# Routing stage of a decoder trunk: GpSimd makes one half of the one-hots in every third row of tokens

## Chip, cores and metric

The kernel runs on one NeuronCore of one Trainium2 chip. Five engines work side by side: TensorE (PE, matmuls), VectorE (DVE), ScalarE (ACT), GpSimd (POOL) and SyncE (SP, which here only issues DMAs). The metric is device time in microseconds (us) of one execution; lower is better.

## What is computed, cut to what matters here

One layer of a hybrid decoder trunk is computed for 1024 prompt tokens and 64 sample tokens: gated delta net and state-space mixer, cross attention to a memory, then a retrieval feed-forward layer ("PEER") and a final norm. The change lies in the feed-forward layer. Each token has 8 heads; each head scores two sets of 128 keys, takes the top 16 sums, and so picks 16 of 128 x 128 experts with a softmax gate:

```python
s_top, i_top = lax.top_k(s, PEER_TOPK)              # two halves of keys
cand_s = s_top[:, :, 0, :, None] + s_top[:, :, 1, None, :]
best_s, pos = lax.top_k(cand_s, PEER_TOPK)          # 16 pairs per head
gate = jax.nn.softmax(best_s, axis=-1)
act = gelu(einsum('thkd,td->thk', peer_u[idx], tb))
return einsum('thk,thkd->td', gate * act, peer_v[idx])
```

The kernel treats the first 3 tiles of 128 tokens by gathering expert rows. For the other 704 tokens it builds, per token, a dense 128 x 128 matrix of gates (first key by second key) and runs all experts densely. That matrix is a product of one-hots: for a token with 128 picks (8 heads x 16), a 128 x 128 one-hot matrix of the first keys times a one-hot matrix of the second keys weighted with the gates.

## The kernel before

The stages run one after the other, each closed by a barrier over all engines: opening, delta net, state-space mixer, output product, attention, queries, `route` (L2114), `experts`, final norm. The change is in `route` alone.

`route` has a prelude, in which VectorE finds the picks of the first tiles, and then six dense tiles: five of 128 tokens (a loop, `Fori(0, DENSE)`) and a last one of 64. A row `w` is 4 tokens (`PICK`), so a full tile has 32 rows and the last one 16, 176 rows in all. Partitions are the 128 picks of a token. Per row:

- VectorE (`make_onehots`, L2356) writes one tile `E[w % 4]` of 128 x 2 x 4 x 128 float32: for both halves of the keys and 4 tokens it compares the constant row `iota` (in SBUF) with the pick's key number, `pickT`, which lies in PSUM bank 4. One instruction makes all 1024 elements. Before it, VectorE waits for `gmm` (L2354): the product of row w - 4 has left this ring slot.
- GpSimd (`weight`, L2266) waits for `onehots` of the row and multiplies the second half (512 elements) in place with the gates `gateT`, and signals `weighted`.
- TensorE (`products`, L2215) waits for `weighted` and for a free PSUM bank (3 banks, `gout`), and makes 4 products, one per token; it signals `gmm`.
- ScalarE (`take_gates`, L2248) copies the 512 gates of the row from PSUM into the tile `G` (two halves of 64 tokens), and SP stores each half with one DMA (L2179).

Between tiles VectorE runs `search_sums` (L2297 to L2342) for the next tile: top-16 search, decoding of the positions, two sets of key terms (L2325). It begins with four additions of two operands in SBUF (L2297, two of L2300, L2303). Before it overwrites the first set of terms it waits for `turned` (L2333), i.e. until TensorE has, behind the tile's products, transposed the next tile's terms into bank 4 (`turn_picks`, L2205, and L2208 for the gates). ScalarE then copies the transposed gates to SBUF (`take_picks`, L2240) and signals `gateT_ready`, for which VectorE and GpSimd wait before row 0. The last tile of 64 tokens has no search in front of it.

The order on each engine is the program's order; all waits are semaphores.

Of the kernel before, what the change touches and what calls it, by code (L numbers as in the profile page):

```python
# [18 lines left out]
ACT = mybir.ActivationFunctionType  # L19
# [5 lines left out]
P = 128  # L25
# [2088 lines left out]
def route(nc, bank, const, d, gd, idx, gate_of, space):  # L2114
# [5 lines left out]
    PH, TK, NK = PHEADS, TOPK, NKEYS  # L2120
    LOW = -3.0e38
    PICK, RING = 4, 4
# [6 lines left out]
    DENSE = LAST - GT  # L2129
    with Phase(nc) as ctx:  # L2130
        def sb(name, shape, dt=F32):
            return ctx.enter_context(nc.sbuf_tensor(f"route_{name}", shape, dt))

        def signal(name, per=1, unit=1, primed=False):
            return Signal(nc, ctx, f"route_{name}", per, unit, primed)
# [5 lines left out]
        iota, wide_ident = sb("iota", [P, NK]), sb("ident_wide", [P, P])  # L2141
# [5 lines left out]
        rank, trial = sb("rank", [P, 2, PH * TK]), sb("rank_trial", [P, 4, PH * TK])  # L2147
        total, blank = sb("total", [P, PH]), sb("blank", [P, 1])
        gate = sb("picked_gates", [P, P])
        gateT = sb("picked_gates_t", [P, P])  # L2150
        pickT = bank[4][:, P:3 * P].rearrange("p (x n) -> p x n", n=P)
        terms = (spare(3, TK * P), sb("key_terms", [P, TK * P]))
        E = [sb(f"onehots{r}", [P, 2, PICK, NK]) for r in range(RING)]
# [6 lines left out]
        onehots, weighted = signal("onehots_ready", ROWS), signal("gated_onehots_ready", ROWS)  # L2160
        gmm, gout = signal("gates_product", ROWS), signal("gates_taken", ROWS)
        stored = [signal(f"gates_stored{r}", 1, 16, True) for r in range(P // BLOCK)]
        sums_found = signal("sums_found")
        VSTEPS = 15
        vec = Steps(nc, ctx, "route_vector_steps", VSTEPS)

        def of_tile(a, i):
            return a[:, i, :, :] if isinstance(i, int) else a[:, bass.ds(i, 1), :, :].rearrange("p o n k -> p (o n) k")

        with nc.Block() as block:  # L2170
            @block.sync
            def _(sp):
                sp.dma_start(iota[:, :], d["iota"].partition_broadcast(P)).then_inc(once.sem, 16)
                sp.dma_start(wide_ident[:, :], d["ident_wide"]).then_inc(once.sem, 16)

                def store(i, rows):
                    for r in range(rows // HALF_ROWS):
                        sp.wait_ge(gout.sem, i * ROWS + (r + 1) * HALF_ROWS + 1)
                        sp.dma_start(gd[:, :, bass.ds(i * 2 + r, 1), :].rearrange("j i o n -> i j (o n)"),  # L2179
                                     G[r][:, :, :].rearrange("i (j x) n -> i j (x n)", x=2)).then_inc(stored[r].sem, 16)  # L2180
                with sp.Fori(0, DENSE) as i:
                    store(i, ROWS)
                store(DENSE, LAST_ROWS)
                sp.wait_ge(stored[0].sem, stored[0].at(1, DENSE))
                sp.wait_ge(stored[1].sem, stored[1].at(1, DENSE - 1))
# [41 lines left out]
            @block.scalar  # L2227
            def _(act):
                for r in range(P // BLOCK):
                    act.sem_inc(stored[r].sem, 16)  # L2230
                act.sem_inc(gmm.sem, RING)
                act.sem_inc(gout.sem, 1)

                def exp(i):
                    act.wait_ge(shifted.sem, shifted.at(1, i))
                    nc.scalar.activation(best[:, :, :], best[:, :, :], ACT.Exp).then_inc(exped.sem, 1)

                def take_picks(i):
                    act.wait_ge(turned.sem, turned.at(1, i))
                    nc.scalar.activation(gateT[:, :], bank[4][:, 0:P], ACT.Copy).then_inc(gateT_ready.sem, 1)  # L2240

                def take_gates(i, rows):
                    for w in range(rows):
                        r, at = w // HALF_ROWS, PICK * (w % HALF_ROWS)
                        if at == 0:
                            act.wait_ge(stored[r].sem, stored[r].at(1, i - 1))
                        act.wait_ge(gmm.sem, gmm.at(w + 1 + RING, i))
                        nc.scalar.activation(G[r][:, :, at:at + PICK].rearrange("p j n -> p n j"),  # L2248
                                             BANKS[w % 3][:, :].rearrange("p (n j) -> p n j", j=NK), ACT.Copy).then_inc(gout.sem, 1)
                for i in range(GT + 1):  # L2250
                    exp(i)
                with act.Fori(0, DENSE) as i:
                    take_picks(i)
                    exp(i + (GT + 1))
                    take_gates(i, ROWS)
                take_picks(DENSE)
                take_gates(DENSE, LAST_ROWS)

            @block.gpsimd
            def _(pool):  # L2260
                def weight(i, rows):
                    pool.wait_ge(gateT_ready.sem, gateT_ready.at(1, i))
                    for w in range(rows):
                        pool.wait_ge(onehots.sem, onehots.at(w + 1, i))
                        at = slice(PICK * w, PICK * w + PICK)
                        nc.gpsimd.tensor_tensor(E[w % RING][:, 1, :, :], E[w % RING][:, 1, :, :],  # L2266
                                                gateT[:, at][:, :, None].to_broadcast([P, PICK, NK]), ALU.mult).then_inc(weighted.sem, 1)
                with pool.Fori(0, DENSE) as i:
                    weight(i, ROWS)
                weight(DENSE, LAST_ROWS)  # L2270

            @block.vector
            def _(v):
# [77 lines left out]
                def make_onehots(i, rows):  # L2351
                    v.wait_ge(gateT_ready.sem, gateT_ready.at(1, i))
                    for w in range(rows):
                        v.wait_ge(gmm.sem, gmm.at(w + 1, i))  # L2354
                        at = slice(PICK * w, PICK * w + PICK)
                        nc.vector.tensor_tensor(E[w % RING][:, :, :, :], iota[:, None, None, :].to_broadcast([P, 2, PICK, NK]),  # L2356
                                                pickT[:, :, at][:, :, :, None].to_broadcast([P, 2, PICK, NK]),
                                                ALU.is_equal).then_inc(onehots.sem, 1)
                v.wait_ge(once.sem, once.at(2))
                search_sums(0, gate_of[:, 0, :], [])  # L2360
                for i in range(GT):
                    to = gate_of[:, i + 1, :] if i + 1 < GT else gate[:, :]
                    op = search_sums(i + 1, to, [(summed, i + 1)])
                    take_indices(i)
                op.then_inc(picked.sem, 1)
                with v.Fori(0, DENSE) as i:
                    search_sums(i + (GT + 1), gate[:, :], [(turned, turned.at(1, i))]).then_inc(picked.sem, 1)
                    make_onehots(i, ROWS)
                make_onehots(DENSE, LAST_ROWS)


# [559 lines left out]
def trunk(nc, d, out):  # L2931

    with Phase(nc) as ctx:
# [51 lines left out]
        with Phase(nc) as part:  # L2985
            gd = nc.dram_tensor("expert_gates", (NKEYS // 2, P, DTOK // BLOCK, 2 * BLOCK), F32, kind="Internal").ap()
            hs = nc.dram_tensor("residual_kept", (KT, P, T), F32, kind="Internal").ap()
            fd = tuple(part.enter_context(nc.sbuf_tensor(f"f_dense_{x}", [P, KT, DTOK], F32R)) for x in ("hi", "lo"))
            xg = part.enter_context(nc.sbuf_tensor("f_rows", [P, GT, D_MODEL], F32))
            idx = part.enter_context(nc.sbuf_tensor("pick_index", [P, GT, PICKS], U32))  # L2990
            gate_of = part.enter_context(nc.sbuf_tensor("pick_gate", [P, GT, PICKS], F32))
            with Phase(nc) as inner:
                fg = tuple(inner.enter_context(nc.sbuf_tensor(f"f_gather_{x}", [P, KT, GTOK], F32R)) for x in ("hi", "lo"))
                fn = tuple(Joined(*x) for x in zip(fg, fd))
                space = h[:, :, :].rearrange("p k n -> p (k n)")
                queries(nc, bank, banks, const, fn, d["w_pq"], h, const["gains"][:, 3, :], (0, 3, 6), d["keysT"], hs, fg, xg, space)
            route(nc, bank, const, d, gd, idx, gate_of, space)
            hd = part.enter_context(nc.sbuf_tensor("residual_dense", [P, KT, DTOK], F32))
            hg = space[:, 0:KT * GTOK].rearrange("p (k n) -> p k n", n=GTOK)
            experts(nc, bank, banks, const, d, gd, fd, xg, idx, gate_of, space, hs, hd, hg)  # L3000
            y = part.enter_context(nc.sbuf_tensor("y_out", [P, KT, T], F32))
            rmsnorm(nc, bank, "final_norm", Joined(hg, hd), y, const["gains"][:, 4, :], const["ident"][:, :], const["ones"][:, :], T, D_MODEL,
                    store=out["y"])
# [97 lines left out]
```

## Time and profile before

| | |
|---|---|
| three runs | 5066.23, 5071.47, 5075.67 us; median 5071.47 |
| the profiled execution | 5076.46 us |
| its span (first to last instruction) | 5074.6 us |
| mean granted TensorE clock, as a share of 2.4 GHz | 0.947 |
| six dense tiles of `route` | from 2640.8 to about 2939 us of the span |

Times in a row are microseconds from the span's start, or durations. A row of a line's instructions gives "min/median/max" in ns of one instruction, and the first and last start. In a row of the timeline, neighbouring instructions of one kind on one engine are merged: start, length from the first start to the last end, kind, "xN" the count; in brackets the engine's idle time before it, and whose work ended that. "Busy" of an engine counts its instructions, not its waits. An instruction of VectorE or GpSimd may start a little before the record of the one before it has ended, so the step from start to start is the better measure of a rate.

### The profile page before, as it was taken

Reading aid. Unit: us, or ns where it says so; the run is one execution under the profiler, and the core shown is the slowest. Engines: PE = TensorE matmul, PEld = TensorE weight load, DVE = VectorE, ACT = ScalarE, POOL = GpSimd, SP = SyncE. Lnnn points to the kernel's source line nnn. Section 1 sums busy time; section 2 is a strip of 40 time slices with the busy share of each in tenths; the row PEclk is TensorE's granted clock in tenths of the full one; section 3 lists DMA queues with packets and bytes.
Section 4 is the critical chain, followed back from the end, with each engine's and each line's share of the span. In section 5 each row is a group of like instructions: output and inputs, shape, how many; then the busy total and the mean of one; then the engine's idle time right before and its main releaser. Section 6 shows DMA issues by size and latency. Waiting matters only on the chain. (4 is left out here: it accounts for less than half of the span.)

```text
span 5074.6 us, 71847 instructions
## 1 busy us (share of the span) xinstructions
PE 4549.0 (90%) x26845; PEld 4073.4 (80%) x26845; DVE 3112.2 (61%) x6498; ACT 1503.3 (30%) x2921; POOL 1701.7 (34%) x987
## 2 busy tenths in 40 slices
PE   7899999997997898799847779999999999999996
PEld 4677777775665898499847779999999999999996
DVE  2445555453656231236799957777777777777786
ACT  2233333331222221122216533333333333333332
POOL 0111111110111331032116545555555555555552
PEclk9999999998999899999978889999999999999998
DMA  4111111112321413221005577878888878878885
GB/s 154 57 40 40 40 40 40 40 23 67 88 54 57 160 35 138 109 74 38 18 2 160 153 256 286 288 274 288 286 292 286 289 278 288 285 280 290 288 294 187
DMA packets 291993, 807.01 MB, mean 159 GB/s; under 512 B 25583, under 2 KB 165279, under 8 KB 237343
## 3 DMA queue, kind: packets, MB, share of 16 engines
q0 software_dynamic: 55296, 402.68, 22.0%
q1 hardware_dynamic: 218014, 354.77, 21.8%
q10 hardware_dynamic: 18432, 46.15, 2.6%
q8 instruction: 167, 2.74, 0.2%
q14 instruction: 84, 0.68, 0.0%
HBM read 720.76 MB, written 82.77 MB: 158 GB/s over the span
## 5 line engine op out<-in xcount | busy, mean ns | idle before, releaser
L127 PE MATMUL psum_banks<-f_dense_hi,exp_u_hi 128*128 128x384 f32 (+1 forms) x2048 | 671.4, 328 | 75.7 <-POOL exp_u_lo L2670 54.3
L2679 POOL DMA_INDIRECT residual<-in_peer_rows,pick_index x384 | 493.2, 1284 | 588.1 <-DVE psum_banks L2891 528.3
L2879 DVE CUSTOM_DVE_ANT_0 residual<-residual,f_rows 128x1024 f32<-128x1024 f32 x384 | 628.7, 1637 | 82.4 <-DMA residual<-in_peer_rows,pick_index 81.5
L127 PE MATMUL psum_banks<-exp_hidden_hi,exp_v_hi 128*128 128x384 f32 (+1 forms) x2048 | 662.8, 324 | 6.1 <-issue 3.0
L129 PE MATMUL psum_banks<-f_dense_hi,exp_u_lo 128*128 128x384 f32 (+1 forms) x2048 | 667.6, 326 | 0.0
L128 PE MATMUL psum_banks<-f_dense_lo,exp_u_hi 128*128 128x384 f32 (+1 forms) x2048 | 667.0, 326 | 0.0
L129 PE MATMUL psum_banks<-exp_hidden_hi,exp_v_lo 128*128 128x384 f32 (+1 forms) x2048 | 662.8, 324 | 0.0
L128 PE MATMUL psum_banks<-exp_hidden_lo,exp_v_hi 128*128 128x384 f32 (+1 forms) x2048 | 661.5, 323 | 0.0
L664 PE MATMUL psum_banks<-x_normed,dn_weights 128*128 128x384 f32 (+1 forms) x1536 | 525.8, 486 | 20.9 <-DMA dn_conv_w<-in_dn_conv_w 20.9
L2891 DVE SCALAR_TENSOR_TENSOR psum_banks<-residual,exp_coefs,psum_banks 128x1024 f32<-128x1024 f32 x381 | 487.3, 1279 | 0.0
L127 PEld LDWEIGHTS psum_banks<-f_dense_hi,exp_u_hi 128*128 128x128 f32 x2048 | 390.4, 191 | 84.1 <-issue 42.0
L954 POOL TENSOR_TENSOR dn_block<-dn_lower,dn_level_masks 128x1152 f32<-128x1152 f32 x56 | 147.2, 2635 | 834.8 <-DVE dn_lower L1028 787.3
L664 PEld LDWEIGHTS psum_banks<-x_normed,dn_weights 128*128 128x128 f32 x1536 | 286.4, 197 | 161.0 <-DMA dn_conv_w<-in_dn_conv_w 21.7
L2670 POOL TENSOR_TENSOR exp_v_lo<-exp_stage,exp_v_hi 128x1024 fp32r<-128x1024 f32 x128 | 324.1, 2532 | 270.4 <-ACT exp_v_hi L2777 269.8
L127 PEld LDWEIGHTS psum_banks<-exp_hidden_hi,exp_v_hi 128*128 128x128 f32 x2048 | 385.0, 188 | 10.7 <-DVE residual_dense L2873 7.1
L128 PEld LDWEIGHTS psum_banks<-f_dense_lo,exp_u_hi 128*128 128x128 f32 x2048 | 390.6, 191 | 0.0
L129 PEld LDWEIGHTS psum_banks<-f_dense_hi,exp_u_lo 128*128 128x128 f32 x2048 | 390.0, 190 | 0.0
L129 PEld LDWEIGHTS psum_banks<-exp_hidden_hi,exp_v_lo 128*128 128x128 f32 x2048 | 385.2, 188 | 0.0
L128 PEld LDWEIGHTS psum_banks<-exp_hidden_lo,exp_v_hi 128*128 128x128 f32 x2048 | 384.8, 188 | 0.0
L2796 ACT ACTIVATE exp_dot_gelus<-exp_dots 128x1 f32<-128x1 f32 x384 | 77.9, 203 | 1032.8 <-DVE exp_dots L2879 1032.6
L2670 POOL TENSOR_TENSOR exp_u_lo<-exp_stage,exp_u_hi 128x1024 fp32r<-128x1024 f32 x128 | 309.8, 2426 | 88.3 <-ACT exp_u_hi L2777 87.0
L2858 DVE TENSOR_TENSOR psum_banks<-psum_banks,exp_gates 128x384 f32<-128x384 f32 (+1 forms) x256 | 135.6, 530 | 312.2 <-ACT psum_banks L2783 309.5
(465 smaller groups left out, 8627.3 us busy)
## 6 DMA issues: line engine op xcount, KB each, us to landing
exp_stage<-in_peer_u SPq DMA_DIRECT2D x128, 512.0 KB, 5.5
exp_stage<-in_peer_v SPq DMA_DIRECT2D x128, 512.0 KB, 4.2
expert_gates<-route_gates SPq DMA_DIRECT2D x11, 4096.0 KB, 15.9
exp_gates<-expert_gates ACTq DMA_DIRECT2D x64, 384.0 KB, 4.8
exp_gates<-expert_gates ACTq DMA_DIRECT2D x64, 320.0 KB, 7.5
dn_weights<-in_w_dn SPq DMA_DIRECT2D x8, 2048.0 KB, 7.3
ssd_row_decay<-gate_rows SPq DMA_DIRECT2D x16, 576.0 KB, 13.6
heads<-mixed_heads SPq DMA_DIRECT2D x16, 544.0 KB, 11.9
```

What stands on the lines that cost most here:

```text
L127: nc.tensor.matmul(out, w[0], x[0], start=start, stop=False)
L128: nc.tensor.matmul(out, w[0], x[1], start=False, stop=False)
L129: return nc.tensor.matmul(out, w[1], x[0], start=False, stop=stop)
L664: mm = nc.tensor.matmul(PROJECTED[j][c][:, 0:n], w[:, k, j, :], xn[:, k, a:a + n], start=(k == 0), stop=(k == KT - 1))
L954: nc.gpsimd.tensor_tensor(BT[:, l % 2, :].rearrange("p (c n) -> p c n", n=CK), LT[:, :].rearrange("p (c n) -> p c n", n=CK), const["level" ...
L2670: nc.gpsimd.tensor_tensor(lo, stage[:, n % 2, :], hi.bitcast(F32), ALU.subtract).then_inc(lo_done.sem, 1)
L2679: nc.gpsimd.indirect_dma_start(slot[:, n % SLOTS, :, :].rearrange("p x n -> p (x n)"), None, d["peer_rows"], bass.IndirectOffsetOnAxis(ap= ...
L2796: nc.scalar.activation(gelus[:, r:r + 1], dots[:, r:r + 1], ACT.Gelu).then_inc(dot_gelu.sem, 1)
L2858: nc.vector.tensor_tensor(b, b, own, ALU.mult).then_inc(gated.sem, 1)
L2879: nc.vector.tensor_tensor_reduce(u, u, xg[:, g, :], 1.0, 0.0, ALU.mult, ALU.add, dots[:, r:r + 1]).then_inc(dotted.sem, 1)
L2891: op = nc.vector.scalar_tensor_tensor(acc, rows, coefs[:, r:r + 1], acc, ALU.mult, ALU.add)
```

## The change

In rows with `w % 3 == 2` (10 of 32 in a full tile, 5 of 16 in the last, 55 of 176) VectorE makes only the first half of the one-hots. GpSimd makes the gated one-hots of the second half by itself: four instructions, one for each token, compare `iota` with the token's column of picks and multiply with its column of gates. GpSimd can't read PSUM, so ScalarE copies the picks of the second half to SBUF (`pick2T`) in `take_picks`, one more copy for each tile. GpSimd's loop over the five full tiles is written out instead of being a hardware loop.

```diff
-        gateT = sb("picked_gates_t", [P, P])
+        gateT, pick2T = sb("picked_gates_t", [P, P]), sb("picked_second_t", [P, P])
...
+        def on_pool(w):
+            return w % 3 == 2
...
                 def take_picks(i):
                     act.wait_ge(turned.sem, turned.at(1, i))
+                    nc.scalar.activation(pick2T[:, :], pickT[:, 1, :], ACT.Copy)
                     nc.scalar.activation(gateT[:, :], bank[4][:, 0:P], ACT.Copy).then_inc(gateT_ready.sem, 1)
...
                 def weight(i, rows):
                     pool.wait_ge(gateT_ready.sem, gateT_ready.at(1, i))
                     for w in range(rows):
+                        at = slice(PICK * w, PICK * w + PICK)
+                        if on_pool(w):
+                            pool.wait_ge(gmm.sem, gmm.at(w + 1, i))
+                            for t in range(PICK):
+                                if t == PICK - 1:
+                                    pool.wait_ge(onehots.sem, onehots.at(w + 1, i))
+                                n = PICK * w + t
+                                op = nc.gpsimd.tensor_scalar(E[w % RING][:, 1, t, :], iota[:, :], pick2T[:, n:n + 1], gateT[:, n:n + 1],
+                                                             ALU.is_equal, ALU.mult)
+                            op.then_inc(weighted.sem, 1)
+                            continue
                         pool.wait_ge(onehots.sem, onehots.at(w + 1, i))
-                        at = slice(PICK * w, PICK * w + PICK)
                         nc.gpsimd.tensor_tensor(E[w % RING][:, 1, :, :], E[w % RING][:, 1, :, :],
                                                 gateT[:, at][:, :, None].to_broadcast([P, PICK, NK]), ALU.mult).then_inc(weighted.sem, 1)
-                with pool.Fori(0, DENSE) as i:
+                for i in range(DENSE):
                     weight(i, ROWS)
                 weight(DENSE, LAST_ROWS)
...
                     for w in range(rows):
                         v.wait_ge(gmm.sem, gmm.at(w + 1, i))
                         at = slice(PICK * w, PICK * w + PICK)
-                        nc.vector.tensor_tensor(E[w % RING][:, :, :, :], iota[:, None, None, :].to_broadcast([P, 2, PICK, NK]),
-                                                pickT[:, :, at][:, :, :, None].to_broadcast([P, 2, PICK, NK]),
+                        sides = 1 if on_pool(w) else 2
+                        nc.vector.tensor_tensor(E[w % RING][:, 0:sides, :, :], iota[:, None, None, :].to_broadcast([P, sides, PICK, NK]),
+                                                pickT[:, 0:sides, at][:, :, :, None].to_broadcast([P, sides, PICK, NK]),
                                                 ALU.is_equal).then_inc(onehots.sem, 1)
```

## Rows read from the trace of the kernel before

**Rows 1.** Busy time of each engine in two full tiles' stretches (first and third).

```profile
core 0: us, PE busy (x) PEld busy (x) DVE busy (x) ACT busy (x) POOL busy (x), PEclk, DMA share, GB/s
2640.80:2697.80 57.00, 44.03 (x321) 39.57 (x321) 55.98 (x156) 34.67 (x34) 33.27 (x32) 0.89 0.52 148
...
2754.80:2811.70 56.90, 44.61 (x321) 40.37 (x321) 55.43 (x153) 34.66 (x34) 33.27 (x32) 0.89 0.52 147
```

**Rows 2.** Timeline of VectorE, the second tile and the search before it.

```profile
2677.59 0.28 DVE L2297 TENSOR_TENSOR route_sums<-residual 128x128 f32 x1
2677.79 1.41 DVE L2300 TENSOR_TENSOR route_sums<-residual 128x192 f32 x2
...
2689.60 3.31 DVE L2325 SCALAR_TENSOR_TENSOR residual<-route_rank,route_top_index_f 128x128 f32<-128x128 f32 x16
...
2697.80 5.74 DVE L2356 TENSOR_TENSOR route_onehots<-route_iota,psum_banks 128x1024 f32<-128x1024 f32 x5
2704.01 1.22 DVE L2356 TENSOR_TENSOR route_onehots<-route_iota,psum_banks 128x1024 f32<-128x1024 f32 x1 [0.47 <-PE psum_banks L2215]
2705.41 29.50 DVE L2356 TENSOR_TENSOR route_onehots<-route_iota,psum_banks 128x1024 f32<-128x1024 f32 x26 [0.18 <-PE psum_banks L2215]
```

**Rows 3.** Who waited for whom, all six tiles (us in total, times, longest us).

```profile
POOL route_onehots L2266 <- DVE route_onehots L2356: 248.7, 16, 152.0
...
DVE route_onehots L2356 <- ACT route_picked_gates_t L2240: 9.9, 1, 9.9
DVE route_onehots L2356 <- PE psum_banks L2215: 3.4, 9, 0.5
```

**Rows 4.** Timeline of ScalarE at the start of the second tile.

```profile
2702.30 1.08 ACT L2248 ACTIVATE route_gates<-psum_banks 128x512 f32<-128x512 f32 x1 [14.39 <-PE psum_banks L2215]
2704.01 1.08 ACT L2248 ACTIVATE route_gates<-psum_banks 128x512 f32<-128x512 f32 x1 [0.62 <-PE psum_banks L2215]
2705.41 4.77 ACT L2248 ACTIVATE route_gates<-psum_banks 128x512 f32<-128x512 f32 x5 [0.32 <-PE psum_banks L2215]
```

**Rows 5.** Busy time in the first tile's first rows and in its later rows (columns as in 1).

```profile
2643.00:2647.00 4.00, 3.78 (x18) 3.79 (x19) 3.57 (x4) 1.08 (x1) 3.64 (x5) 0.51 0.00 0
2647.00:2677.00 30.00, 30.00 (x219) 26.10 (x219) 29.97 (x27) 29.08 (x28) 27.07 (x27) 1.00 0.44 125
```

**Rows 6.** VectorE's one-hots, and its 512-element operation with one input in PSUM.

```profile
L2356 DVE TENSOR_TENSOR route_onehots<-route_iota,psum_banks x176: 1205/1210/1223, 2640.8 to 2934.0; 128x1024 f32<-128x1024 f32 x176
...
L1101 DVE TENSOR_TENSOR dn_sample_out<-dn_sample_out,psum_banks x8: 686/686/689, 273.1 to 1154.7; 128x512 f32<-128x512 f32 x8
```

**Rows 7.** GpSimd's multiplications; two back to back (delta net stage); the last tile's rows.

```profile
L2266 POOL TENSOR_TENSOR route_onehots<-route_onehots,route_picked_gates_t x176: 1038/1040/1042, 2642.1 to 2935.3; 128x512 f32<-128x512 f32 x176
...
L954 POOL TENSOR_TENSOR dn_block<-dn_lower,dn_level_masks x56: 2623/2636/2647, 209.5 to 1107.9; 128x1152 f32<-128x1152 f32 x56
...
209.46 5.22 POOL L954 TENSOR_TENSOR dn_block<-dn_lower,dn_level_masks 128x1152 f32<-128x1152 f32 x2 [80.96 <-DVE dn_lower L1028]
...
2925.07 11.22 POOL L2266 TENSOR_TENSOR route_onehots<-route_onehots,route_picked_gates_t 128x512 f32<-128x512 f32 x10 [0.43 <-DVE route_onehots L2356]
```

**Rows 8.** GpSimd's fills without a tensor input, back to back (timelines of two stages).

```profile
127.16 0.26 POOL L939 MEMSET dn_qkv<- 128x192 f32 x1 [126.26 <-POOLq L67]
127.35 1.01 POOL L940 MEMSET dn_k_masked<- 128x1088 f32 x1
...
1654.28 0.15 POOL L1734 MEMSET w_heads_squares<- 128x64 f32 x1 [64.19 <-POOLq L67]
1654.36 1.06 POOL L1735 MEMSET w_heads_squares<- 128x1152 f32 x1
```

**Rows 9.** GpSimd's operations with two tensor inputs, by size (ns min/median/max).

```profile
L2485 POOL TENSOR_TENSOR f_gather_lo<-query_normed,f_gather_hi x5: 1012/1021/1746, 2272.5 to 2285.0; 128x384 fp32r<-128x384 f32 x5
L2485 POOL TENSOR_TENSOR f_dense_lo<-query_normed,f_dense_hi x5: 1687/1697/1712, 2273.4 to 2286.7; 128x704 fp32r<-128x704 f32 x5
```

**Rows 10.** The end of the first tile's rows: GpSimd's last multiplication; VectorE's L2300 in all tiles.

```profile
2677.74 1.04 POOL L2266 TENSOR_TENSOR route_onehots<-route_onehots,route_picked_gates_t 128x512 f32<-128x512 f32 x1
...
L2300 DVE TENSOR_TENSOR route_sums<-residual x18: 277/317/1208, 2543.7 to 2851.3; 128x192 f32 x5, 128x128 f32 x5, 128x192 f32<-128x192 f32 x4, 128x128 f32<-128x128 f32 x4
```

**Rows 11.** The transposed gates: TensorE's last step, ScalarE's copy; SP's stores of the gates.

```profile
2686.98 0.27 PE L2208 MATMUL psum_banks<-const_ident,route_picked_gates 128*128 128x128 f32 x1
...
L2240 ACT ACTIVATE route_picked_gates_t<-psum_banks x6: 277/277/277, 2631.6 to 2916.3; 128x128 f32<-128x128 f32 x6
...
DMA to landing us min/median/max: 15.9/15.9/17.1
```

## The prediction

> **What bounds the stage now.** I read first the busy time by stretch, one stretch for each tile, to see which engine has no slack. A full tile takes 57.0 us, and in it VectorE is busy 55 to 56 us, GpSimd 33.3, ScalarE 34.7, TensorE 44 to 45 [rows 1]. So VectorE paces the tile as a whole: a saving on it counts as long as no other engine becomes the slowest in its own part of the tile.
>
> Next, VectorE's timeline, to split the tile [rows 2]. From the first one-hot (2697.80) the 32 rows run to 2734.9, some 37 us; the search that stands in front of them (from 2677.59) takes 20.2 us. In the steady part 26 one-hots fill 29.50 us: (29.50 - 1.21) / 25 = 1.131 us from start to start, so three rows take 3.39 us. The waits say the same: GpSimd waits for VectorE's one-hots, while VectorE waits only 3.4 us for products in the whole stage and once 9.9 us for the transposed gates (in front of the last tile, which has no search) [rows 3].
>
> The third view is the other engines' own limit. When ScalarE has a backlog, it takes a row in (4.77 - 1.08) / 4 = 0.92 us [rows 4], and TensorE feeds it at that rate; for three rows 2.77 us. But this holds only for a warm TensorE: in the first rows of a tile its granted clock is 0.51 (the 1.2 GHz level), after it sat idle through the search; later it is 1.00 (2.4 GHz) [rows 5]. At the lower level the products come late: row 4 can start only when product 0 is out, which ScalarE sees at 2702.30, and rows 5 and 6 do wait, 0.47 and 0.18 us [rows 2, 4].
>
> **The change, part by part.**
>
> *VectorE's half rows.* 55 instructions shrink from 1024 to 512 elements. 1024 take 1.210 us; the nearest row with 512 elements, also one input in PSUM, takes 0.686 [rows 6]. Saved: 0.524 us each, so a third row steps by 0.61 us, and three rows need 2 x 1.131 + 0.61 = 2.87 us on VectorE.
>
> *Where that can count.* Rows 2 and 5 of each tile fall in the cold part: VectorE would only reach row 4 or 6 earlier and wait there for products 0 to 2, whose times don't change. That leaves rows 8, 11, ... 29 (8 in each of five tiles) and 8, 11, 14 in the last: 43 rows.
>
> *GpSimd's rows.* The multiplication takes 1.040 us [rows 7]. Two GpSimd operations back to back take 5.22 us where one takes 2.635, so the second starts 0.05 us before the first ends [rows 7]; a multiplication thus steps by 0.99 us when nothing is waited for. In a third row it is replaced by four compare-and-multiply instructions of 128 elements, each at a step that I call t. Three rows then need 2 x 0.99 + 4t. Against 3.39 us before, GpSimd is no slower as long as t is under 0.353; against VectorE's 2.87, it is hidden as long as t is under 0.22. So t decides the case, and no row shows this operation.
>
> *Bounds for t.* Below: a fill, with no tensor input, steps by 0.08 us for 64 elements and 0.19 for 192 [rows 8], so 0.135 for 128. Above: with two tensor inputs, 384 elements take 1.012 and 704 take 1.687 us [rows 9], i.e. 2.11 ns an element and 0.202 us fixed; less 0.05 overlap, 128 elements step by 0.152 + 0.270 = 0.42 us. The new instruction has one tensor input but must also fetch two columns (pick and gate) for each partition; if that costs the fixed part once more, the upper end is 0.42 + 0.15 = 0.57. I take the middle between no input and two, 0.28, and a third of the fixed part (0.05) for the columns: t = 0.33. The ends, 0.135 and 0.57, stay for the range.
>
> *The sum.* Three rows: 1.98 + 4 x 0.33 = 3.30 us, now paced by GpSimd, 0.09 less than 3.39; times 43, a gain of 4.0 us.
>
> *Is VectorE released early?* With GpSimd behind, VectorE finishes its last one-hot ahead of GpSimd and could begin the next search sooner: one row, 1.13 us, in each of five tiles. I count nothing of it, because of one row: the first wide addition of the search (L2300) took 1.21 us in a tile and 0.28 to 0.32 otherwise; it started at 2677.79, and GpSimd's last multiplication ran from 2677.74 to 2678.78 [rows 2, 10]. The search already stands still until GpSimd's last row is done. The Trainium skill (SBUF — State Buffer, Who interferes with whom) states it as a rule: a VectorE operation with two SBUF inputs and a GpSimd operation that reads SBUF take turns, and the later one blocks fully; the trace agrees, with 0.9 us lost. By it the credit is nothing and the sum stays; without it the gain would be some 6 us larger. The one-hots have one input in SBUF and one in PSUM, and the multiplications beside them spread by only 4 ns (1038 to 1042) [rows 7], so in the rows the two don't disturb each other.
>
> *Edits that cost little.* ScalarE's second copy (as the first, 0.28 us [rows 11]) is hidden by the search in five tiles: the transposed gates are out of TensorE at 2687.25, and VectorE needs them at 2697.80. In front of the last tile VectorE waits for just this chain [rows 3], so it costs 0.28 us once. GpSimd's loop written out: the last tile's rows are straight code already and step by (11.22 - 1.04) / 9 = 1.131 us as the others [rows 7]; nothing. The new wait for `gmm` on GpSimd is one that VectorE has to pass as well, for the same row; behind it queue GpSimd's next rows, and it is met when GpSimd lags. The search's wait for `turned` has 2689.60 - 2687.25 = 2.35 us of slack [rows 2, 11] and both sides shift together. The stores land in 15.9 us [rows 11], and their tile half isn't written again for some 38 us. The stage then ends earlier by what is gained, and nothing behind the barrier changes.
>
> Net 4.0 - 0.3 = 3.7 us less: the profiled execution's 5076.46 would become 5072.8. It lies 5.0 us above the median; on the median of 5071.47 the forecast is **5067.8 us**.
>
> **The rivals.**
>
> *Faster: one-input operations run at the fill's rate.* Then t is the fixed 0.152 plus 128 x 0.86 ns (the fill's step from 64 to 192 elements [rows 8]), 0.26 us; three rows take 3.03, and 43 x 0.36 - 0.3 = 15.3 us are gained: 5056. The Trainium skill (GPSIMD Engine Reference, Engine selection) says that GpSimd's one-input operations run roughly at line rate; no row here shows one. If t is under 0.22, VectorE paces the rows: 43 x 0.524 - 0.3 = 22.2 us, 5049, the most there is to win. For it: the fills. Against it: two arithmetic steps and two columns for each instruction. Together 0.33.
>
> *Slower: GpSimd becomes the bound.* At t = 0.45 three rows take 3.78 us, 0.39 more than before: 43 x 0.39 + 0.3 = 17 us, 5088; at the end of 0.57, 38 us. It decides from t = 0.353 on and shows beyond noise from 0.41. For it: four instructions pay the fixed part four times where the multiplication paid it once, and the row at two inputs is already at 0.42. The Trainium skill (GPSIMD Engine Reference, Performance pitfalls for Q7 kernels) gives some 102 cycles for each small read that doesn't overlap; an estimate from that page's 1.2 GHz is 0.085 us, for two columns 0.17 on top of 0.26, and the time 5085. 0.31.
>
> *Nothing is taken off VectorE*, if 512 elements cost what 1024 do: against it stand both rows of [rows 6]; it would end as the slower case and has no chance of its own.
>
> **How the numbers follow.** A measurement of this kernel can tell about 0.2%, 10 us, from no change. With 43 x (1.98 + 4t - 3.39) + 0.3, that is t from 0.295 to 0.41. My t of 0.33 lies inside, with 0.36; below it 0.33, above it 0.31. The forecast's own range is 5061 to 5081. For 8 in 10 it reaches to the full gain, 5050, and to t = 0.47, 20 us, 5092.
>
> **What would show it.** The step of VectorE in a third row (0.61 us); the step of GpSimd's four instructions, which is t; the step of three rows from row 8 on (3.30, or 2.87 or more than 3.39); whether GpSimd's idle time for one-hots turns into VectorE's wait for products, which it should in my case; L2300 blocked as before or longer. If VectorE doesn't wait beyond today's 3.4 us, GpSimd isn't the pace and the forecast is too slow; if three rows take over 3.6 us, it is too fast.

## The result, and the profile after

The changed kernel takes 5162.68 us (median of 4 runs, 5159.0 to 5166.76) against 5068.85 (5063.25 to 5075.67) for the kernel before: a ratio of 1.0184, interval 1.0171 to 1.0196, some 93 us slower. The forecast was 5067.8 with a range to 5092; the result lies outside.

The profiled execution has a span of 5163.6 us, 89.0 more than before's 5074.6. The stage explains it: from the first one-hot to the first load of the next stage it took 2640.8 to 2955.4, 314.6 us, and takes 2644.5 to 3047.1 now, 402.6, so 88.0 more. The first two tiles by stretch (columns as in [rows 1]):

```profile
2644.50:2717.50 73.00, 50.12 (x321) 47.28 (x321) 52.46 (x156) 34.09 (x35) 53.43 (x62) 0.80 0.39 110
2717.50:2790.60 73.10, 47.87 (x321) 44.85 (x321) 52.72 (x157) 33.56 (x35) 53.40 (x62) 0.83 0.41 117
```

A tile takes 73 us instead of 57 [rows 1]. VectorE's busy time went down (55.98 to 52.46), GpSimd's up from 33.3 to 53.4: what was taken off VectorE came back several times over on GpSimd. TensorE's granted clock in a tile fell too, from 0.89 to 0.80 and 0.83, but that isn't what paces the rows, as the waits below show. GpSimd's and VectorE's timelines in the first tile, with which [rows 2] and [rows 7] are to be compared:

```profile
2653.17 3.11 POOL L2275 TENSOR_SCALAR route_onehots<-route_iota,route_picked_second_t,route_picked_gates_t 128x128 f32<-128x128 f32 x4
2656.25 2.03 POOL L2280 TENSOR_TENSOR route_onehots<-route_onehots,route_picked_gates_t 128x512 f32<-128x512 f32 x2
2658.27 3.11 POOL L2275 TENSOR_SCALAR route_onehots<-route_iota,route_picked_second_t,route_picked_gates_t 128x128 f32<-128x128 f32 x4
...
2693.22 2.35 DVE L2371 TENSOR_TENSOR route_onehots<-route_iota,psum_banks 128x1024 f32<-128x1024 f32 x2 [0.88 <-PE psum_banks L2218]
2695.48 0.28 DVE L2311 TENSOR_TENSOR route_sums<-residual 128x128 f32 x1
2695.68 0.73 DVE L2314 TENSOR_TENSOR route_sums<-residual 128x192 f32 x2
2696.34 1.05 DVE L2317 TENSOR_TENSOR route_sums<-residual 128x64 f32 x1
...
2709.34 3.33 DVE L2339 SCALAR_TENSOR_TENSOR residual<-route_rank,route_top_index_f 128x128 f32<-128x128 f32 x16 [1.60 <-PE psum_banks L2211]
...
2717.55 4.07 DVE L2371 TENSOR_TENSOR route_onehots<-route_iota,psum_banks 128x1024 f32<-128x1024 f32 x4
```

There is no bracket behind GpSimd's rows, from its start at 2645.88 to the end of the tile's last row (2699.40): it never idles there. From 2653.17 to 2658.27 three rows take 5.10 us, of which the four compare-and-multiply instructions take 3.08 (2653.17 to 2656.25) and two multiplications 2.02. So **t is 0.77 us**, where 0.33 was forecast with 0.57 as the upper end. The first tile's one-hots take 50.96 us on VectorE (2644.52 to 2695.48), before 36.8 [rows 2]; the search takes 22.1 (to 2717.55), before 20.2. The waits name the new pace:

```profile
DVE route_onehots L2371 <- PE psum_banks L2218: 102.2, 90, 2.7
PEld psum_banks L2218 <- POOL route_onehots L2275: 80.0, 55, 2.5
PE psum_banks L2218 <- POOL route_onehots L2275: 68.7, 55, 2.3
```

VectorE's wait for products (3.4 us in [rows 3]) is 102.2: the ring is full, TensorE waits for GpSimd, and it does so once in each of the 55 rows. GpSimd itself waits for nothing there, so it sets the pace.

### The profile page after: what moved, and what is told of

The parts are those of the page before. It is cut to its first block and busy times, and to the rows that moved or that the text cites. A ratio compares the mean times of both kernels' runs of the same rounds, so it can differ in the third digit from the quotient of the medians.

```text
span 5163.6 us, 71849 instructions
## 1 busy us (share of the span) xinstructions
PE 4574.1 (89%) x26845; PEld 4106.4 (80%) x26845; DVE 3092.1 (60%) x6498; ACT 1500.1 (29%) x2927; POOL 1810.9 (35%) x1152
## 5 line engine op out<-in xcount | busy, mean ns | idle before, releaser
L2218 PE MATMUL psum_banks<-route_onehots 128*128 128x128 f32 x1408 | 229.4, 333 | 128.4 <-POOL route_onehots L2275 68.7
```

Of the source, the lines that this page charges most:

```text
L2218: mm = nc.tensor.matmul(BANKS[w % 3][:, P * t:P * t + P], E[w % RING][:, 0, t, :], E[w % RING][:, 1, t, :], start=True, stop=True)
```

## The experiments

**What the instruction costs, by itself.** A list of GpSimd operations stands in front of the changed kernel, on tiles of its own, four of each kind back to back:

```diff
+nc.gpsimd.tensor_scalar(a2[...], src[:, 0:P], p, g, ALU.is_equal, ALU.mult)        # L2976
+nc.gpsimd.tensor_scalar(a0[...], src[:, 0:P], 1.0, 2.0, ALU.is_equal, ALU.mult)    # L2978
+nc.gpsimd.tensor_scalar(a1[...], src[:, 0:P], p, 2.0, ALU.is_equal, ALU.mult)      # L2980
+nc.gpsimd.tensor_scalar(a3[...], src[:, 0:P], p, None, ALU.is_equal)               # L2982
+nc.gpsimd.tensor_scalar(a4[...], src[:, 0:P], p, None, ALU.mult)                   # L2984
...
+nc.gpsimd.tensor_scalar(a8[...], src[:, 0:P], p, g, ALU.mult, ALU.mult)            # L2992
```

> The changed kernel with a list of GpSimd operations in front of it, four back to back of each kind, all other engines idle; its time is longer by that list and says nothing, only the steps from start to start count. In the changed kernel the compare-and-multiply of 128 elements steps by 0.77 us, where 0.33 was forecast. Theory 'columns': the two per-partition scalars are a fixed price. Then 32 elements step by about 0.68, 512 by about 1.1, with immediates in place of the columns 128 elements step by 0.25 to 0.3, and with one column by about half the difference more. Theory 'elements': the loop itself costs some 4 to 6 ns an element. Then 32 elements step by 0.2 to 0.35, 512 by 2.3 to 3.1, and immediates change nothing. Theory 'compare': it is the is_equal that is dear. Then mult alone and mult with mult step by 0.25 to 0.35, and is_equal alone by over 0.6. The gating multiplication of two tensors should step by 0.99 at 512 elements, as beside VectorE.

GpSimd's timeline of the list:

```profile
1.42 3.13 POOL L2976 TENSOR_SCALAR price_eq_mul<-price_src,price_col 128x128 f32<-128x128 f32 x4
4.53 2.45 POOL L2978 TENSOR_SCALAR price_immediates<-price_src 128x128 f32<-128x128 f32 x4
6.98 2.78 POOL L2980 TENSOR_SCALAR price_one_column<-price_src,price_col 128x128 f32<-128x128 f32 x4
9.74 2.33 POOL L2982 TENSOR_SCALAR price_eq<-price_src,price_col 128x128 f32<-128x128 f32 x4
12.06 2.34 POOL L2984 TENSOR_SCALAR price_mul<-price_src,price_col 128x128 f32<-128x128 f32 x4
14.40 1.80 POOL L2986 TENSOR_SCALAR price_eq_mul<-price_src,price_col 128x32 f32<-128x32 f32 x4
16.19 8.22 POOL L2988 TENSOR_SCALAR price_eq_mul<-price_src,price_col 128x512 f32<-128x512 f32 x4
24.40 6.17 POOL L2990 TENSOR_SCALAR price_mul<-price_src,price_col 128x512 f32<-128x512 f32 x4
30.57 1.73 POOL L2992 TENSOR_SCALAR price_mul_mul<-price_src,price_col 128x128 f32<-128x128 f32 x4
32.27 1.46 POOL L2994 TENSOR_TENSOR price_pair_gate<-price_src,price_col 128x128 f32<-128x128 f32 x4
33.70 4.02 POOL L2996 TENSOR_TENSOR price_pair_gate<-price_src,price_col 128x512 f32<-128x512 f32 x4
```

The step of one is a quarter of the way to the next row's start. Compare-and-multiply with two columns: 0.45 us at 32 elements, 0.78 at 128, 2.05 at 512, so 3.3 to 3.4 ns an element and a fixed part of 0.34. With immediates 0.61, with one column 0.69: each column costs 0.08 us, both together a fifth of the 0.78. Theory "elements" is nearest, though its numbers were missed (0.45 at 32 elements where 0.2 to 0.35 was expected, 2.05 at 512 where 2.3 to 3.1 was) and immediates do change the price; "columns" is a part of it. "Compare" falls in the form expected: the compare alone (0.58) costs what the multiplication alone does (0.585). But two multiplications with two columns take only 0.43, less than one multiplication with one column, so the price depends on the pair of operations and not on their number. Why one pair is dearer than another, no run here shows. With the other engines idle the price is the same as beside VectorE's one-hots (0.78 and 0.77), so no contention is in it.

**No third rows.** `on_pool` never holds; the copy and the written-out loop remain.

```diff
-            return w % 3 == 2
+            return w < 0
```

> The changed kernel with no row given to GpSimd: what is left of the change is the second copy on ScalarE and GpSimd's loop written out. If the loss is the price of GpSimd's new instructions, this is the kernel before: within 5 us of it. If the written-out loop (its instructions have to be brought in) or the copy has a part in it, 20 us or more of the 94 us stay.

Measured: ratio 1.0002, interval 0.9992 to 1.0013. Nothing of the loss is there.

**Fewer instructions.** One or two tokens instead of four in a third row; the others are left out, and the second halves of the ring are zeroed once before the first row. The cut shows one token; for two, they are `range(2)` and `2 - 1`:

```diff
-                            for t in range(PICK):
-                                if t == PICK - 1:
+                            for t in range(1):
+                                if t == 1 - 1:
```

> The changed kernel, but in a third row GpSimd makes the one-hots of one token instead of four; those of the other three tokens are left out (their products are made with what the slot held). Theory 'price': three rows of GpSimd take 1.98 + 0.77 = 2.75 us, less than VectorE's 2.87, VectorE paces the rows, and the whole saving of its half rows comes in: 43 x 0.524 = 22 us faster than before (16 to 24). Rival 'VectorE's saving is worth nothing, the other engines pace the rows anyway': no difference to before. Rival 'the wait for the product on GpSimd, or sharing the slot, is what costs': slower than before by 20 us or more.

> As the run with one token, but with two tokens made and two left out. Theory 'price': three rows take 1.98 + 2 x 0.77 = 3.52 us, 0.13 more than before's 3.39, so 43 to 55 rows times 0.13: 5 to 8 us slower than before, between the run with one token and the changed kernel. Rival as there: the loss doesn't follow the number of instructions.

Measured: with one token 0.9959 of before (0.9945 to 0.9973), 21 us faster; with two 1.0009 (0.9997 to 1.0022), some 5 us slower, an interval that takes in no change. GpSimd's timelines, one token first:

```profile
2715.98 0.79 POOL L2276 TENSOR_SCALAR route_onehots<-route_iota,route_picked_second_t,route_picked_gates_t 128x128 f32<-128x128 f32 x1
2716.74 2.12 POOL L2281 TENSOR_TENSOR route_onehots<-route_onehots,route_picked_gates_t 128x512 f32<-128x512 f32 x2
2718.84 0.79 POOL L2276 TENSOR_SCALAR route_onehots<-route_iota,route_picked_second_t,route_picked_gates_t 128x128 f32<-128x128 f32 x1
```

```profile
2714.23 1.59 POOL L2276 TENSOR_SCALAR route_onehots<-route_iota,route_picked_second_t,route_picked_gates_t 128x128 f32<-128x128 f32 x2
2715.76 2.07 POOL L2281 TENSOR_TENSOR route_onehots<-route_onehots,route_picked_gates_t 128x512 f32<-128x512 f32 x2
2717.78 1.60 POOL L2276 TENSOR_SCALAR route_onehots<-route_iota,route_picked_second_t,route_picked_gates_t 128x128 f32<-128x128 f32 x2
```

Three rows take 2.86 us with one token (2715.98 to 2718.84): that is VectorE's pace as the prediction worked it out, 2.87. With two tokens they take 3.55, GpSimd's. VectorE's saving is real; GpSimd has room for about one such instruction in three rows.

**The same four instructions, without the compare.**

```diff
-                                                             ALU.is_equal, ALU.mult)
+                                                             ALU.mult, ALU.mult)
```

> The changed kernel with the compare of GpSimd's four instructions replaced by a multiplication (so the second half of a third row is not a one-hot): same count, same operands, same columns, same waits. By the price list it steps by 0.43 us instead of 0.78. Theory 'price of the compare': three rows take 1.98 + 4 x 0.43 = 3.69 us, 0.30 more than before's 3.39, times 43 to 55 rows: 13 to 17 us slower than before instead of 94. Rival 'four instructions with two columns each are too many, whatever they do': 60 us slower or more.

Measured: 1.0031 (1.0016 to 1.0046), 16 us slower, as the price theory had it.

```profile
2714.67 1.73 POOL L2275 TENSOR_SCALAR route_onehots<-route_iota,route_picked_second_t,route_picked_gates_t 128x128 f32<-128x128 f32 x4
2716.37 2.04 POOL L2280 TENSOR_TENSOR route_onehots<-route_onehots,route_picked_gates_t 128x512 f32<-128x512 f32 x2
2718.39 1.74 POOL L2275 TENSOR_SCALAR route_onehots<-route_iota,route_picked_second_t,route_picked_gates_t 128x128 f32<-128x128 f32 x4
```

Three rows: 3.72 us. Count, operands and waits are unchanged; the price alone took away five sixths of the loss.

**Every sixth row.**

```diff
-            return w % 3 == 2
+            return w % 6 == 2
```

> The changed kernel with GpSimd's rows at w % 6 == 2: 28 rows instead of 55. Theory 'price': six rows take 5 x 0.99 + 3.11 = 8.06 us on GpSimd against 6.79 before, 1.27 more, times 28: some 35 us slower than before. Rival 'the ring of four rows lets VectorE run ahead, so a rare dear row is absorbed': under 10 us slower.

Measured: 1.0069 (1.0050 to 1.0088), 35 us slower. Six rows take 8.10 us, between the first and the last of these rows:

```profile
2713.51 3.11 POOL L2275 TENSOR_SCALAR route_onehots<-route_iota,route_picked_second_t,route_picked_gates_t 128x128 f32<-128x128 f32 x4
2716.59 5.03 POOL L2280 TENSOR_TENSOR route_onehots<-route_onehots,route_picked_gates_t 128x512 f32<-128x512 f32 x5
2721.61 3.11 POOL L2275 TENSOR_SCALAR route_onehots<-route_iota,route_picked_second_t,route_picked_gates_t 128x128 f32<-128x128 f32 x4
```

The ring can't absorb it: GpSimd is the slower one on average, and a buffer helps only against unevenness.

**Work moved into idle time.** GpSimd idles for some 20 us while VectorE searches, ScalarE too for most of it. In the next two runs one of them makes the second half of rows 0 to 2 there, in the five full tiles, and no third rows are given to GpSimd:

```diff
+                    for w in range(ahead):                  # GpSimd, before its rows
+                        for t in range(PICK):
+                            op = nc.gpsimd.tensor_scalar(E[w % RING][:, 1, t, :], iota[:, :], pick2T[...], gateT[...], ALU.is_equal, ALU.mult)
+                        op.then_inc(early.sem, 1)
...
+                        if w < ahead:                       # TensorE
+                            pe.wait_ge(early.sem, early.at(w + 1, i))
+                            pe.wait_ge(onehots.sem, onehots.at(w + 1, i))
```

> GpSimd makes the second half not in every third row but in rows 0 to 2 of the five full tiles, ahead of time, while VectorE searches (it idles there for some 20 us; its twelve instructions take 9.3). TensorE waits for both makers in these rows. Theory 'port': the search's additions and term makers, which run in just that time, have two operands in SBUF; GpSimd's and VectorE's instructions then stop each other, the search gets longer by 3 to 9 us in each tile, and the kernel is slower than before by 10 to 35 us. Rival 'idle time is free': row 0's product can start 1.65 us earlier, and five tiles gain 5 to 8 us.

```diff
+    op = nc.scalar.activation(apart[:, w, t, :], iota[:, :], ACT.Square, bias=pick2T[...])       # ScalarE; pick2T = -pick
...
+    op = nc.scalar.activation(E[w % RING][:, 1, t, :], apart[:, w, t, :], ACT.Relu, bias=gateT[...], scale=gateN[...])
```

> As the run before, but ScalarE makes the second half of rows 0 to 2 during the search: the square of (key minus pick), then relu(gate - gate x square), two passes of 128 x 128 for each token, 24 in a tile at some 0.2 us. GpSimd has nothing to do with these rows. Theory 'port': ScalarE doesn't stop VectorE; the search keeps its 20.2 us, TensorE starts each tile 1.65 us earlier, 5 to 8 us faster than before (0.1 to 0.16%). Rival 'the start of a tile is bound by the cold TensorE whatever comes first': no difference.

Measured: by GpSimd 1.0000 (0.9987 to 1.0013), neither theory, though the interval (7 us either way) takes in the low end of the 5 to 8 us that the rival gave. By ScalarE **0.9979** (0.9966 to 0.9992), 11 us faster than the kernel before, 4 to 17 by the interval; nothing is left out in it, and it beats both kernels. VectorE's and GpSimd's timelines with GpSimd as the maker:

```profile
2679.70 0.28 DVE L2311 TENSOR_TENSOR route_sums<-residual 128x128 f32 x1
...
2691.99 3.58 DVE L2339 SCALAR_TENSOR_TENSOR residual<-route_rank,route_top_index_f 128x128 f32<-128x128 f32 x16
...
2700.95 4.13 DVE L2371 TENSOR_TENSOR route_onehots<-route_iota,psum_banks 128x512 f32<-128x512 f32 x5
...
2690.02 11.70 POOL L2274 TENSOR_SCALAR route_onehots<-route_iota,route_picked_second_t,route_picked_gates_t 128x128 f32<-128x128 f32 x12 [9.12 <-ACT route_picked_gates_t L2248]
```

and with ScalarE:

```profile
2697.96 4.14 DVE L2383 TENSOR_TENSOR route_onehots<-route_iota,psum_banks 128x512 f32<-128x512 f32 x5
...
2745.09 3.31 DVE L2351 SCALAR_TENSOR_TENSOR residual<-route_rank,route_top_index_f 128x128 f32<-128x128 f32 x16
...
2753.28 4.14 DVE L2383 TENSOR_TENSOR route_onehots<-route_iota,psum_banks 128x512 f32<-128x512 f32 x5
...
2688.21 3.60 ACT L2258 ACTIVATE route_apart<-route_iota,route_picked_second_t 128x128 f32<-128x128 f32 x12
2691.72 4.72 ACT L2264 ACTIVATE route_onehots<-route_apart,route_picked_gates_t,route_picked_gates_n 128x128 f32<-128x128 f32 x12
```

With ScalarE a tile takes 55.3 us (2697.96 to 2753.28), 1.7 less than before; ScalarE sees the first product 2.85 us behind the first one-hot (2700.81), before 4.50 [rows 2, 4]; the search keeps its 20.2 us (from its first addition at 2733.07 to 2753.28) and the 16 term makers their 3.31 [rows 2]. ScalarE's two passes step by 0.29 and 0.39 us, dearer than the 0.2 expected, but they still fit into the search. With GpSimd the term makers take 3.58, and the twelve instructions 11.70 instead of 9.3: the two slow each other, GpSimd the more. The search grew from 20.2 to 21.25 us (2679.70, its first addition, to 2700.95), which eats what the early rows bring: a tile takes 57.1 us (2700.95 to 2758.03), as before.

## Why the prediction was wrong

*What bounds the stage, where the waits are, and VectorE's terms* held. VectorE's half one-hot took 0.68 us (0.686 taken), and in the run with one token, where GpSimd is hidden, 21 us came in of the 22.2 that the prediction gave as the most to win.

*GpSimd's formula* held: 2 x 0.99 + 4t gives 5.1 us at the measured t, and 5.10 was measured; it also gave the runs with two tokens (3.52 against 3.55), without the compare (3.69 against 3.72) and with every sixth row (8.06 against 8.10).

*The step that failed is "Bounds for t"*: 0.33, upper end 0.57, measured 0.77. The upper end took it that an operation with one tensor input can't have a dearer element than one with two. It has: 3.3 ns an element against 2.11 [rows 9], with a fixed part of 0.34. The columns were priced at 0.05 us for both and cost 0.08 each. The Trainium skill (GPSIMD Engine Reference, Performance pitfalls for Q7 kernels) gives some 102 cycles for a small read that doesn't overlap, at that page's 1.2 GHz an estimate of 0.085 us. The 0.08 us a column agrees with it, but that a column is fetched by such a read no run here shows. The Trainium skill's rule that one-input operations run roughly at line rate (GPSIMD Engine Reference, Engine selection) fails for this instruction, and the measurement decides: a multiplication with one column takes 1.54 us for 512 elements, where the two-tensor multiplication takes 1.00.

*The rival "GpSimd becomes the bound" had the right mechanism* and the point from which it decides (0.353), with too small a price: its end of 0.57 gave 38 us. The row at two inputs was taken for a ceiling and was none.

*"Where that can count", 43 rows*, holds for a gain alone. At 5.10 us GpSimd is slower than even the cold TensorE of a tile's first rows (it runs without a gap from 2645.88 on), so all 55 rows count: 55 x 1.71 (5.10 less 3.39) = 94 us; 43 rows would give 74. That the medians differ by 93 is in part luck: the stage grew by 88.0. The 3.4 us that VectorE waited for products before [rows 3] stood in the cold rows already and come off, and so do 2.8 us of an early release, the next point: 87.8.

*"I count nothing" for an early release* was too strict. VectorE's last one-hot ends at 2695.57 in the first tile, and GpSimd's last multiplication at 2699.40 (2697.37 + 2.03); the search begins in between. Its last addition is held up (1.05 us; the one at 2679.12 in the kernel before took 0.21), then its other steps go on beside GpSimd. The search's wait for `turned`, which I gave 2.35 us of slack with both sides shifting together, then stops it for 1.60 us: VectorE had run ahead, TensorE had not. What is left shows in GpSimd's pause between two tiles: 20.3 us in each of the four searches before, 19.3 to 20.1 now, 2.8 us less in all.

GpSimd's rows at the end of that tile and its pause (in the bracket); then the same pause in the kernel before:

```profile
2693.95 3.44 POOL L2275 TENSOR_SCALAR route_onehots<-route_iota,route_picked_second_t,route_picked_gates_t 128x128 f32<-128x128 f32 x4
2697.37 2.03 POOL L2280 TENSOR_TENSOR route_onehots<-route_onehots,route_picked_gates_t 128x512 f32<-128x512 f32 x2
2718.91 2.10 POOL L2280 TENSOR_TENSOR route_onehots<-route_onehots,route_picked_gates_t 128x512 f32<-128x512 f32 x2 [19.51 <-DVE route_onehots L2371]
```

```profile
2699.09 5.57 POOL L2266 TENSOR_TENSOR route_onehots<-route_onehots,route_picked_gates_t 128x512 f32<-128x512 f32 x5 [20.31 <-DVE route_onehots L2356]
```

*The edits priced at little or nothing*: the copy and the written-out loop cost nothing that the run without third rows shows (its interval reaches 4 us down and 7 up). The new wait for `gmm` isn't in that run, but GpSimd never idles at it in the tile above, and the run with one token, which has it, is 21 us faster than before.

## What to carry to other kernels

An engine with 40% of idle time can still be full where it counts: GpSimd had 0.42 us free in three rows, and it was given 2.1 more. Before an operation with no row in the trace is moved to another engine, run it there by itself, in its exact form (operations, columns, size); the span from the nearest rows is no bound if the form differs. The idle time to use is the one outside the paced loop, on an engine that doesn't slow the one that is busy then: here ScalarE left the search at 20.2 us, GpSimd made it 21.25.

## What was not expected of the hardware

The price of GpSimd's tensor-with-scalars operation depends on the pair of operations: two multiplications with two columns 0.43 us for 128 elements, one multiplication with one column 0.585, compare and multiply 0.78.

GpSimd's instructions and VectorE's operations with two inputs in SBUF hold each other up, and it isn't always the same one that loses. Behind the two-tensor multiplication an addition stood still for 0.9 us [rows 10]. Beside the compare-and-multiply the addition at 2696.34 took 1.05 us instead of 0.21, and GpSimd's four took 3.44 instead of 3.11. But in the run where GpSimd makes the early rows, no term maker took more than 0.378 us (0.28 undisturbed), while GpSimd's own instructions went from 0.79 to a median of 1.07. What decides who loses is not shown:

```profile
L2274 POOL TENSOR_SCALAR route_onehots<-route_iota,route_picked_second_t,route_picked_gates_t x60: 787/1065/1216, 2634.9 to 2871.3; 128x128 f32<-128x128 f32 x60
...
L2339 DVE SCALAR_TENSOR_TENSOR route_key_terms<-route_rank,route_top_index_f x144: 276/281/378, 2561.5 to 2870.4; 128x128 f32<-128x128 f32 x144
```
